# Last attention stage: transposes three units behind the scores, four row buffers, late normalising, rounding on ScalarE

## The chip, the cores and the metric

The kernel runs on one core of a Trainium2 chip. The metric is device time in microseconds (us), lower is better. The kernel before takes 2942.43 us, the median of three runs (2941.71 to 2944.08).

## The reference, cut to what matters

The program is three transformer blocks in float32 on 512 tokens of width 1024. The change is in the attention of the last block, where eight query heads of width 64 share two key heads. Each query attends to the keys at or before it, through two branches (selected blocks, and a window). With 512 tokens and sixteen blocks of 64 chosen from eight, every causal key is in both, so a branch is a causal softmax attention over up to 512 keys:

```python
s_sel = jnp.einsum('bqhgd,bhqkd->bhgqk', qc, kg).astype(f32) * scale
p_sel = masked_softmax(s_sel, (key_pos <= t[:, None])[:, :, None])
o_sel = jnp.einsum('bhgqk,bhqkd->bqhgd', p_sel.astype(vg.dtype), vg)
...
s_win = jnp.einsum('bqhgd,bkhd->bhgqk', qc, kwc).astype(f32) * scale
p_win = masked_softmax(s_win, wmask)
...
o = g[..., 0:1] * o_cmp + g[..., 1:2] * unchunk(o_sel) + g[..., 2:3] * unchunk(o_win)
return o.reshape(bsz, seq, ATTN_WIDTH) @ w_o
```

The third branch, o_cmp, attends to 16 compressed keys; its weights are ready when the stage begins. g are gates per query, head and branch.

## The kernel before

Each engine has its own hand-written program; semaphores join them, and an engine works through its program in order. Most of the time goes to large projections whose float32 operands are split into a rounded part and a rest (hi and lo), with three products each. They all record their matmuls at line 658 (the helper `mm`).

The stage of this change follows the projections of the last block. It goes over 32 units, `NSA_UNITS` (L559): four head pairs p, in each four query blocks i of 128 queries, in each two branches b. Unit (p, i, b) does both heads of the pair against (i+1)*128 keys, `nsa_width`. So in a pair the widths, in 128 keys, are 1, 1, 2, 2, 3, 3, 4, 4. I write unit 0 to 7 for the units of a pair, w1 to w4 for the widths.

A unit goes through these steps, and every engine has a loop over n, each iteration of which handles several units at different stages:

- PE (L1531 to L1591): scores(n), two matmuls into PSUM slot n % 2 (`nsa_scores`); turn(n-2), transposes of 128x128 tiles of normalised rows into PSUM slot 2, the only one for turned rows (`nsa_turn`, L1554); output(n-3), products of values and turned rows, added up in PSUM for the pair, in slot 4 or 5 (`nsa_output`). A turn waits for the normalised rows and for slot 2 to be drained. Output of a unit with b = 0 also adds the compressed branch.
- DVE (L2971 to L3004): on unit n the mask on the diagonal tile (L2988) and the row maximum (L2989); on unit n-1 a reciprocal of the sums (L2998), the gates (L2999) and the scaling of the rows (L3002). Ahead of these, when the last unit of a pair is four iterations back, the pair's output is rounded (L2980) and the rest is formed (L2981), for the projections that follow.
- ScalarE (ACT, L2058 to L2078): exp of unit n with its row sums (L2070), from the PSUM scores to row buffer `NP[n % 3]`; then the copy of the turned rows of unit n-2 out of slot 2 (L2077) to `NPT`, which output reads.

The statistics of a unit (maximum, sums, inverse) have two sets of columns, by n % 2. In iteration 5 ScalarE rounds and DVE splits three weight chunks that follow (L1644, L2206). After the loop PE waits until the outputs of pairs 2 and 3 are rounded, and starts the gate projections of the next stage.

Of the kernel before, what the change touches and what calls it, by code (L numbers as in the profile page):

```python
# [17 lines left out]
F32 = mybir.dt.float32  # L18
F32R = mybir.dt.float32r
I32 = mybir.dt.int32  # L20
ALU = mybir.AluOpType
# [3 lines left out]
P = 128  # L25
# [145 lines left out]
def build(nc, io, known):  # L171
# [6 lines left out]
    with ExitStack() as ctx:  # L178
# [32 lines left out]
        def const(name, rows=slice(0, P)):  # L211
            a, n = C_AT[name]
            return C[rows, a:a + n]
# [5 lines left out]
        def sem(name):  # L219
            return ctx.enter_context(nc.semaphore(name))  # L220
# [53 lines left out]
        rope_done = sem("rope_done")  # L274
        row_max = sem("row_max")
        rows_normalised = sem("rows_normalised")
        shared_key_spread = sem("shared_key_spread")
        condition_ready = sem("condition_ready")
        sines = sem("sines")
# [30 lines left out]
        def slot(key):  # L310
            return known.get(("job", key), (0, 1))[0]
# [42 lines left out]
        def part(buf, at, *dims):  # L354
            n = int(np.prod(dims))
            v = buf[:, at:at + n]
            if len(dims) == 1:
                return v
            names = "abcd"[:len(dims)]
            return v.rearrange(f"p ({' '.join(names)}) -> p {' '.join(names)}",  # L360
                               **dict(zip(names, dims)))
# [100 lines left out]
            return X[:, 2 * l + q // 2, S + P * (q % 2):S + P * (q % 2) + P]  # L462


        NP = part(Y, 8192, 3, 1024)
        NPT = (part(Y, 11264, 1024), part(Y, 13824, 1024))
        PC = part(Y, 12288, 4, 8, 16)
        PCT = part(Y, 12800, S)
# [128 lines left out]

        def nsa_stat(n):

            at = 8 * (n % 2)  # L600
            return stat[:, at:at + 2], stat[:, at + 2:at + 4], stat[:, at + 4:at + 6]

        def mod_columns(n):
# [52 lines left out]
        def _(pe):  # L656
# [888 lines left out]
            def nsa_turn(u, n):  # L1545
                key, i = (u, "turned"), u[2]
                take(key, 2)
                if turn(key) > 1:
                    pe.wait_ge(psum_drained[slot(key)], turn(key) - 1)
                pe.wait_ge(rows_normalised, value("rows_normalised", u))  # L1550
                for t in range(2):
                    for c in range(i + 1):
                        at = (t * (i + 1) + c) * P
                        ins = pe.transpose(PS[slot(key)][:, at:at + P],  # L1554
                                           NP[:, n % 3, t * S + c * P:t * S + c * P + P], const("ident"))
                ins.then_inc(psum_filled[slot(key)], 1)

            def nsa_output(u, n):
                _, p, i, b = u
                key = ("nsa_out", p)  # L1560
                if i == b == 0:
                    take(key, 4 + p % 2)
                    if turn(key) > 1:
                        pe.wait_ge(psum_drained[slot(key)], turn(key) - 1)
                outs = [PS[slot(key)][HD * t:HD * t + HD, i * P:(i + 1) * P] for t in range(2)]
                if b == 0:
                    for t in range(2):
                        mm(outs[t], VC[:, 2 * p + t, :], PCT[:, i * P:(i + 1) * P], True, False)
                pe.wait_ge(psum_drained[slot((u, "turned"))], turn((u, "turned")))
                for c in range(i + 1):  # L1570
                    for t in range(2):
                        at = (t * (i + 1) + c) * P
                        ins = mm(outs[t], (VSL, VWN)[b][:, c, (p // 2) * HD:(p // 2 + 1) * HD],
                                 NPT[n % 2][:, at:at + P], False, b == 1 and c == i)
                if i == 3 and b:
                    ins.then_inc(psum_filled[slot(key)], 1)

            pe.wait_ge(psum_drained[slot(("ksel", 1, "ms"))], turn(("ksel", 1, "ms")))
            for n in range(len(NSA_UNITS) + 3):
                if n < len(NSA_UNITS):  # L1580
                    nsa_scores(NSA_UNITS[n], n)
                if n == 1:
                    for key in (("vg_out", 0), ("vg_out", 1)):
                        pe.wait_ge(psum_drained[slot(key)], turn(key))
                    compressed_turned()
                if n == 3:
                    pe.wait_ge(psum_drained[slot(("cmp_turned",))], turn(("cmp_turned",)))
                if 2 <= n < len(NSA_UNITS) + 2:
                    nsa_turn(NSA_UNITS[n - 2], n - 2)
                if n >= 3:  # L1590
                    nsa_output(NSA_UNITS[n - 3], n - 3)  # L1591


            for p in range(2, 4):
# [23 lines left out]
        def _(act):  # L1618
# [6 lines left out]
            def copy_out(key, dst, rows=slice(0, P), lo=0, n=T, scale=1.0, func=ACT.Copy):  # L1625
                act.wait_ge(psum_filled[slot(key)], turn(key))
                ps = PS[slot(key)]
                act.activation(dst, ps[rows, lo:lo + n], func, scale=scale).then_inc(psum_drained[slot(key)], 1)  # L1628
# [426 lines left out]
            flat = PC[:].rearrange("p a b c -> p (a b c)")  # L2055
            act.activation(flat, flat, ACT.Exp).then_inc(cmp_exped, one("cmp_exped"))
            values_and_gates()
            for n in range(len(NSA_UNITS) + 2):  # L2058
                if n == 2:
                    copy_out(("cmp_turned",), PCT, n=S)  # L2060
                if n == 5:
                    for c in range(3):
                        more_weights(("in2", "vg", c))
                if n < len(NSA_UNITS):
                    u = NSA_UNITS[n]
                    key, w = (u, "scores"), nsa_width(u)
                    top, sums, _ = nsa_stat(n)
                    act.wait_ge(row_max, value("row_max", u))
                    for t in range(2):
                        ins = act.activation(NP[:, n % 3, t * S:t * S + w], PS[slot(key)][:, t * S:t * S + w],  # L2070
                                             ACT.Exp, bias=top[:, t:t + 1], accum_out=sums[:, t:t + 1])
                    ins.then_inc(psum_drained[slot(key)], 1)
                if n >= 2:
                    u = NSA_UNITS[n - 2]
                    key, w = (u, "turned"), nsa_width(u)
                    act.wait_ge(psum_filled[slot(key)], turn(key))
                    act.activation(NPT[n % 2][:, 0:2 * w], PS[slot(key)][:, 0:2 * w], ACT.Copy)\  # L2077
                        .then_inc(psum_drained[slot(key)], 1)  # L2078

            act.wait_ge(branches_split, value("branches_split"))  # L2080
# [82 lines left out]
        def _(dve):  # L2163
# [804 lines left out]
            tt(rows_, rows_, mx.unsqueeze(2).broadcast_to((P, 32, 16)), ALU.mult).then_inc(cmp_weights, one("cmp_weights"))  # L2968


            for n in range(len(NSA_UNITS) + 4):  # L2971
                if n == 5:
                    for c in range(3):
                        more_weights(("in2", "vg", c))
                if n >= 4 and NSA_UNITS[n - 4][2:] == (3, 1):
                    p = NSA_UNITS[n - 4][1]
                    key = ("nsa_out", p)
                    dve.wait_ge(psum_filled[slot(key)], turn(key))
                    hi, lo = (ONS[:, a, p, :] for a in range(2))
                    link(dve.tensor_copy(hi, PS[slot(key)]))  # L2980
                    tt(lo, PS[slot(key)], hi.bitcast(F32), ALU.subtract).then_inc(psum_drained[slot(key)], 1)  # L2981
                if n < len(NSA_UNITS):
                    u = NSA_UNITS[n]
                    key, w = (u, "scores"), nsa_width(u)
                    dve.wait_ge(psum_filled[slot(key)], turn(key))
                    both = PS[slot(key)].rearrange("p (t c) -> p t c", t=2)
                    diagonal = both[:, :, w - P:w]
                    link(tt(diagonal, diagonal, const("after").unsqueeze(1).broadcast_to((P, 2, P)), ALU.add))  # L2988
                    dve.tensor_reduce(nsa_stat(n)[0], both[:, :, 0:w], AX_X, ALU.max, negate=True)\  # L2989
                        .then_inc(row_max, one("row_max", u))  # L2990
                if 1 <= n <= len(NSA_UNITS):
                    u = NSA_UNITS[n - 1]
                    _, p, i, b = u
                    w = nsa_width(u)
                    _, sums, inverse = nsa_stat(n - 1)
                    dve.wait_ge(psum_drained[slot((u, "scores"))], turn((u, "scores")))
                    gates = GT[:, i, 6 * p:6 * p + 6].rearrange("p (t b) -> p t b", b=3)[:, :, 1 + b]
                    link(dve.reciprocal(inverse, sums))  # L2998
                    link(tt(inverse, inverse, gates, ALU.mult))  # L2999
                    for t in range(2):  # L3000
                        rows = NP[:, (n - 1) % 3, t * S:t * S + w]
                        ins = ts(rows, rows, inverse[:, t:t + 1], None, ALU.mult)  # L3002
                    ins.then_inc(rows_normalised, one("rows_normalised", u))


            for n, (src, dst) in enumerate(((U, US), (CX, CXS))):
# [237 lines left out]
```

## Time and profile before

| | us |
|---|---|
| median of three runs | 2942.43 |
| lowest, highest | 2941.71, 2944.08 |
| the profiled execution | 2946.5 |
| its span in the profile | 2944.6 |
| PE busy | 2826.3 (96%) |
| PE weight loads busy | 2313.4 (79%) |
| DVE busy | 1388.8 (47%) |
| ScalarE busy | 969.7 (33%) |
| the stage of the change, about | 2199 to 2302 |

The span is the time between first and last recorded instruction of that one execution; the profiled execution took 1.9 us more, and 4.1 us more than the median. PE is the engine that fills the span. Its matmuls are pipelined, so "busy" doesn't mean at its peak. In the timeline each row has its start, its duration, the engine and line, the operation with its shapes, and in brackets how long the engine had been idle and what ended it; rows of one line that follow on each other are merged with their count. The distance from start to start is what an instruction costs its engine; a duration includes a tail that overlaps the next.

### The profile page before, as it was taken

The page shows a single profiled execution, that of the slowest core. Times are in us where ns is not written, and L with a number is a line of the kernel's source. Part 1 is how long each engine was busy: PE and PEld are TensorE (multiplying, and loading weights), DVE is VectorE, ACT ScalarE, POOL GpSimd, SP SyncE. Part 2 cuts the span into 40 slices and gives each one's busy share as a digit, 9 for nine tenths or more (in the row PEclk, how much of TensorE's full clock was granted, in tenths as well). Part 3 has the DMA queues.
Part 4 walks back from the last instruction along what each step waited for, and adds up shares of the span by engine and source line. Part 5 has one row for each costly group of instructions (what it writes and reads, how often), then busy time and mean ns, then how long its engine had stood idle before and what let it go on. Part 6 is the DMA issues. An engine that isn't in the chain of part 4 may idle for free.

```text
span 2944.6 us, 43108 instructions
## 1 busy us (share of the span) xinstructions
PE 2826.3 (96%) x18438; PEld 2313.4 (79%) x18438; DVE 1388.8 (47%) x2453; ACT 969.7 (33%) x1561; POOL 62.8 (2%) x53
## 2 busy tenths in 40 slices
PE   7999999999999998999999999999997999999999
PEld 5876578888888887876788888887774788888887
DVE  3454553433233334326756637458477534443333
ACT  2144552422112224115635323332145322332222
POOL 2000000100000000000001002000000000000000
PEclk9989999999999999999999999999999999999999
DMA  6232101122332230110011332311220132322322
GB/s 261 87 99 73 41 13 46 58 101 104 116 124 101 103 113 29 62 60 22 1 58 61 105 108 86 115 44 58 86 83 22 58 100 93 94 79 86 108 95 85
DMA packets 67790, 238.53 MB, mean 81 GB/s; under 512 B 7440, under 2 KB 10640, under 8 KB 66960
## 3 DMA queue, kind: packets, MB, share of 16 engines
q1 hardware_dynamic: 67312, 234.20, 23.8%
q8 instruction: 147, 2.41, 0.3%
q10 hardware_dynamic: 288, 1.57, 0.1%
q14 instruction: 43, 0.35, 0.0%
HBM read 233.64 MB, written 2.10 MB: 80 GB/s over the span
## 4 chain that ended last, share of the span: by engine, by line
PE 90%; DVE 6%; ACT 2%; issue 1%; DMA 1%; SPq 0%; DVEq 0%; ACTq 0%
PE PSA L658 87%; PE PSA L964 2%; PE PSA L1244 1%; DVE WS L2206 1%; DMA Y<-in_early 1%; DVE stat L2989 1%; ACT Y L2070 1%; PE PSA L1554 0%; DVE HS L2376 0%; ACT Y L2077 0%; ACT WS L1644 0%; DVE PSA L2988 0%; ACT HS L1731 0%; DVE X L2314 0%; DVE X L2348 0%
## 5 line engine op out<-in xcount | busy, mean ns | idle before, releaser
L658 PE MATMUL PSA<-HS,WS 128*128 128x512 f32 (+1 forms) x6672 | 1354.8, 363 | 23.4 <-DVE HS L2376 12.8
L658 PEld LDWEIGHTS PSA<-HS,WS 128*128 128x128 f32 x6672 | 1127.5, 190 | 237.8 <-issue 34.7
L2206 DVE TENSOR_TENSOR WS<-W,WS 128x1024 fp32r<-128x1024 f32 (+2 forms) x318 | 364.1, 1147 | 608.0 <-ACT WS L1644 606.9
L1644 ACT ACTIVATE WS<-W 128x1024 fp32r<-128x1024 f32 (+2 forms) x318 | 313.8, 989 | 795.5 <-PE PSA L658 424.9
L658 PE MATMUL PSA<-YS,WS 128*128 128x512 f32 (+1 forms) x2232 | 471.1, 372 | 3.5 <-DVE YS L3021 3.5
L658 PEld LDWEIGHTS PSA<-YS,WS 128*128 128x128 f32 x2232 | 393.0, 189 | 79.4 <-DVE YS L3021 3.9
L658 PE MATMUL PSA<-Y 128*64 128x128 f32 (+8 forms) x2368 | 284.1, 341 | 18.3 <-ACT Y L1792 6.1
L658 PEld LDWEIGHTS PSA<-Y 128*64 128x64 f32 (+3 forms) x2368 | 174.1, 153 | 97.9 <-issue 70.3
L1628 ACT ACTIVATE Y<-PSA 128x512 f32<-128x512 f32 (+5 forms) x77 | 53.3, 699 | 250.7 <-PE PSA L658 250.7
L658 PE MATMUL PSA<-HS,YS 128*128 128x512 f32 (+1 forms) x696 | 127.9, 341 | 4.5 <-issue 4.1
L658 PEld LDWEIGHTS PSA<-HS,YS 128*128 128x128 f32 x696 | 107.6, 191 | 21.5 <-issue 7.3
L2521 DVE TENSOR_TENSOR Y<-Y,PSA 128x512 f32<-128x512 f32 (+1 forms) x66 | 51.2, 775 | 137.3 <-PE PSA L658 129.2
L658 PE MATMUL PSA<-WS,HS 128*128 128x512 f32 (+2 forms) x528 | 99.2, 351 | 5.1 <-DVE Y L2246 4.8
L1792 ACT ACTIVATE Y<-PSA,stat 128x768 f32<-128x768 f32 (+4 forms) x96 | 67.7, 706 | 105.4 <-DVE stat L2474 74.1
L658 PEld LDWEIGHTS PSA<-WS,HS 128*128 128x128 f32 x528 | 86.2, 197 | 18.3 <-issue 6.1
L658 PE MATMUL PSA<-YS,HS 128*128 128x256 f32 (+1 forms) x624 | 92.4, 303 | 2.4 <-DVE X L2270 1.2
L2493 DVE TENSOR_TENSOR YS<-Y,YS 128x512 fp32r<-128x512 f32 (+1 forms) x66 | 52.2, 791 | 82.6 <-ACT YS L1808 82.6
L658 PEld LDWEIGHTS PSA<-YS,HS 128*128 128x128 f32 x624 | 82.6, 190 | 9.0 <-issue 1.7
L2474 DVE TENSOR_REDUCE stat<-PSA 128x1 f32<-128x768 f32 (+4 forms) x96 | 67.9, 712 | 39.2 <-PE PSA L658 37.5
L2503 DVE SCALAR_TENSOR_TENSOR Y<-PSA,PR,Y 128x511 f32<-128x511 f32 x66 | 41.6, 658 | 91.6 <-ACT Y L1818 91.3
L1818 ACT ACTIVATE Y<-PSA,PR 128x768 f32<-128x768 f32 (+1 forms) x44 | 39.0, 886 | 134.2 <-PE PSA L658 134.1
L658 PE MATMUL PSA<-Y,C 128*32 128x64 f32 (+5 forms) x508 | 71.0, 309 | 4.8 <-DVE X L2314 3.0
(332 smaller groups left out, 2297.3 us busy)
## 6 DMA issues: line engine op xcount, KB each, us to landing
W<-in_weights SPq DMA_DIRECT2D x396, 512.0 KB, 3.5
Y<-in_early SPq DMA_DIRECT2D x4, 2048.0 KB, 19.8
W<-in_weights SPq DMA_DIRECT2D x24, 256.0 KB, 2.6
X<-in_x SPq DMA_DIRECT2D x4, 768.0 KB, 21.1
W<-in_weights SPq DMA_DIRECT2D x24, 128.0 KB, 2.1
Y<-in_ssm ACTq DMA_DIRECT2D x1, 1024.0 KB, 6.9
out<-X SPq DMA_DIRECT2D x1, 1024.0 KB, 4.6
C<-in_consts SPq DMA_DIRECT2D x1, 948.5 KB, 33.3
```

Source lines behind the costliest of these rows:

```text
L658: return pe.matmul(out, lhsT, rhs, start=first, stop=last)
L964: ins = pe.transpose(PAIR_T[:, (nk * t + c) * P:(nk * t + c + 1) * P], rows[:, c * P:(c + 1) * P], const("ident"))
L1244: ins = pe.transpose(PS[slot(key)][:, c * P:(c + 1) * P], P0D[:, n % 3, c * P:(c + 1) * P], const("ident"))
L1628: act.activation(dst, ps[rows, lo:lo + n], func, scale=scale).then_inc(psum_drained[slot(key)], 1)
L1644: act.activation(split_home(n)[:, 0, 0:f], W[:, c % W_RING, 0:f], ACT.Copy)\
L1792: act.activation(pair_rows(u, n, t)[:, 0:w], PS[slot(key)][:, 0:w], ACT.Exp, bias=top[:, t:t + 1], accum_out=sums[:, t:t + 1])\
L1818: act.activation(gc, ps[:, 0:n], ACT.Identity, scale=par("conv_w", f * 66 + 22 + m, 1), bias=par("conv_b", f * 22 + m, 1)).then_inc(gate_b ...
L2206: tt(home[:, 1, 0:f], W[:, c % W_RING, 0:f], home[:, 0, 0:f].bitcast(F32), ALU.subtract)\
L2474: ins = dve.tensor_reduce(pair_stat(n)[0][:, t:t + 1], ps[:, 0:k], AX_X, ALU.max, negate=True)
L2493: tt(a[:, 1, m - ms[0], :], GC[:, m % 3, 0:n], a[:, 0, m - ms[0], :].bitcast(F32), ALU.subtract).then_inc(activated, one("activated", (f, m)))
L2503: ins = stt(gc[:, lo + 1:lo + nn], ps[:, lo:lo + nn - 1], par("conv_w", f * 66 + m, 1), gc[:, lo + 1:lo + nn], ALU.mult, ALU.add)
L2521: tt(gc[:, 0:n], gc[:, 0:n], ps[:, 0:n], ALU.mult).then_inc(psum_drained[slot(("up", f, m))], 1)
```

## The change

PE: turn works on unit n-3 and output on unit n-4, so the loop has one iteration more. ScalarE: the copy of turned rows is of unit n-3; exp writes into one of four row buffers; and when the last unit of a pair is five iterations back, it first writes the rounded output of the pair. DVE: normalising works on unit n-2, and the two rounding instructions ahead of the mask go; in their place the rest is formed at the end of the iteration, after a wait for ScalarE's rounding. Statistics have three sets of columns. The fourth row buffer lies where nothing else is held at that time.

```diff
-        NP = part(Y, 8192, 3, 1024)
+        NP = [part(Y, at, 1024) for at in (8192, 9216, 10240, 14848)]
...
-            at = 8 * (n % 2)
+            at = 8 * (n % 3)
...
-            for n in range(len(NSA_UNITS) + 3):
+            for n in range(len(NSA_UNITS) + 4):
...
-                if n == 3:
+                if n == 4:
                     pe.wait_ge(psum_drained[slot(("cmp_turned",))], turn(("cmp_turned",)))
-                if 2 <= n < len(NSA_UNITS) + 2:
-                    nsa_turn(NSA_UNITS[n - 2], n - 2)
-                if n >= 3:
-                    nsa_output(NSA_UNITS[n - 3], n - 3)
+                if 3 <= n < len(NSA_UNITS) + 3:
+                    nsa_turn(NSA_UNITS[n - 3], n - 3)
+                if n >= 4:
+                    nsa_output(NSA_UNITS[n - 4], n - 4)
...
-            for n in range(len(NSA_UNITS) + 2):
+            for n in range(len(NSA_UNITS) + 5):
                 if n == 2:
                     copy_out(("cmp_turned",), PCT, n=S)
+                if n >= 5 and NSA_UNITS[n - 5][2:] == (3, 1):
+                    p = NSA_UNITS[n - 5][1]
+                    key = ("nsa_out", p)
+                    act.wait_ge(psum_filled[slot(key)], turn(key))
+                    act.activation(ONS[:, 0, p, :], PS[slot(key)], ACT.Copy)\
+                        .then_inc(heads_rounded, one("heads_rounded", p))
...
-                if n >= 2:
-                    u = NSA_UNITS[n - 2]
+                if 3 <= n < len(NSA_UNITS) + 3:
+                    u = NSA_UNITS[n - 3]
                     key, w = (u, "turned"), nsa_width(u)
                     act.wait_ge(psum_filled[slot(key)], turn(key))
-                    act.activation(NPT[n % 2][:, 0:2 * w], PS[slot(key)][:, 0:2 * w], ACT.Copy)\
+                    act.activation(NPT[(n - 3) % 2][:, 0:2 * w], PS[slot(key)][:, 0:2 * w], ACT.Copy)\
                         .then_inc(psum_drained[slot(key)], 1)
...
-            for n in range(len(NSA_UNITS) + 4):
+            for n in range(len(NSA_UNITS) + 5):
...
-                if n >= 4 and NSA_UNITS[n - 4][2:] == (3, 1):
-                    p = NSA_UNITS[n - 4][1]
-                    key = ("nsa_out", p)
-                    dve.wait_ge(psum_filled[slot(key)], turn(key))
-                    hi, lo = (ONS[:, a, p, :] for a in range(2))
-                    link(dve.tensor_copy(hi, PS[slot(key)]))
-                    tt(lo, PS[slot(key)], hi.bitcast(F32), ALU.subtract).then_inc(psum_drained[slot(key)], 1)
...
-                if 1 <= n <= len(NSA_UNITS):
-                    u = NSA_UNITS[n - 1]
+                if 2 <= n < len(NSA_UNITS) + 2:
+                    u = NSA_UNITS[n - 2]
...
+                if n >= 5 and NSA_UNITS[n - 5][2:] == (3, 1):
+                    p = NSA_UNITS[n - 5][1]
+                    key = ("nsa_out", p)
+                    hi, lo = (ONS[:, a, p, :] for a in range(2))
+                    dve.wait_ge(heads_rounded, value("heads_rounded", p))
+                    tt(lo, PS[slot(key)], hi.bitcast(F32), ALU.subtract).then_inc(psum_drained[slot(key)], 1)
```

## Rows read from the trace of the kernel before

**Rows 1.** Page, part 1: busy us, share of the span, instructions, by engine.
```profile
PE 2826.3 (96%) x18438; PEld 2313.4 (79%) x18438; DVE 1388.8 (47%) x2453; ACT 969.7 (33%) x1561; POOL 62.8 (2%) x53
```

**Rows 2.** Windows: busy us (instructions) of each engine, granted clock, DMA share, GB/s.
```profile
2240.00:2260.00 20.00, 16.66 (x158) 10.79 (x156) 15.55 (x43) 11.75 (x34) 0.00 (x0) 1.00 0.01 2
...
2219.00:2222.00 3.00, 2.64 (x16) 1.98 (x16) 2.19 (x5) 2.07 (x6) 0.00 (x0) 0.53 0.28 115
```

**Rows 3.** Waits in 2200:2300: who waited for whom, total us, times, longest.
```profile
PE PSA L1554 <- ACT Y L2077: 23.0, 20, 5.0
...
DVE PSA L2988 <- PE PSA L658: 14.7, 13, 2.1
...
DVE stat L2998 <- ACT Y L2070: 0.3, 1, 0.3
```

**Rows 4.** Timeline of a pair: start us, us, engine, line, operation, [idle <-releaser].
```profile
2232.58 0.43 DVE L2988 TENSOR_TENSOR PSA<-PSA,C 128x256 f32<-128x256 f32 x1 [1.22 <-PE PSA L658]
...
2233.65 0.15 DVE L2998 RECIPROCAL stat<-stat 128x2 f32<-128x2 f32 x1
...
2233.77 0.47 ACT L2070 ACTIVATE Y<-PSA,stat 128x256 f32<-128x256 f32 x1 [1.45 <-DVE stat L2989]
...
2234.43 0.68 DVE L2980 CAST YS<-PSA 128x512 fp32r<-128x512 f32 x1
...
2234.68 0.38 ACT L2077 ACTIVATE Y<-PSA 128x256 f32<-128x256 f32 x1
...
2235.15 0.69 DVE L2981 TENSOR_TENSOR YS<-PSA,YS 128x512 fp32r<-128x512 f32 x1
...
2235.76 0.42 DVE L2988 TENSOR_TENSOR PSA<-PSA,C 128x256 f32<-128x256 f32 x1
...
2237.74 0.42 DVE L2988 TENSOR_TENSOR PSA<-PSA,C 128x256 f32<-128x256 f32 x1
...
2239.08 0.15 DVE L2998 RECIPROCAL stat<-stat 128x2 f32<-128x2 f32 x1
...
2240.97 0.66 PE L1554 MATMUL PSA<-C,Y 128*128 128x128 f32 x4 [0.81 <-ACT Y L2077]
...
2241.55 1.93 PE L658 MATMUL PSA<-Y 128*64 128x128 f32 x16
...
2243.53 0.43 DVE L2988 TENSOR_TENSOR PSA<-PSA,C 128x256 f32<-128x256 f32 x1 [0.85 <-PE PSA L658]
...
2247.46 0.87 PE L1554 MATMUL PSA<-C,Y 128*128 128x128 f32 x6 [1.50 <-ACT Y L2077]
...
2248.26 1.52 PE L658 MATMUL PSA<-Y 128*64 128x128 f32 x20
...
2249.83 0.43 DVE L2988 TENSOR_TENSOR PSA<-PSA,C 128x256 f32<-128x256 f32 x1 [0.77 <-PE PSA L658]
...
2251.45 1.02 ACT L2077 ACTIVATE Y<-PSA 128x1024 f32<-128x1024 f32 x1
...
2252.53 1.09 PE L1554 MATMUL PSA<-C,Y 128*128 128x128 f32 x8
...
2253.55 1.95 PE L658 MATMUL PSA<-Y 128*64 128x128 f32 x24
...
2254.79 0.30 PEld L658 LDWEIGHTS PSA<-Y 64*128 64x128 f32 x4 [0.17 <-issue]
...
2255.54 0.43 DVE L2988 TENSOR_TENSOR PSA<-PSA,C 128x256 f32<-128x256 f32 x1 [1.39 <-PE PSA L658]
```

**Rows 5.** Timeline, fill and drain of the attention stage.
```profile
2208.56 0.43 DVE L2988 TENSOR_TENSOR PSA<-PSA,C 128x256 f32<-128x256 f32 x1 [1.91 <-PE PSA L658]
...
2219.36 1.54 PE L1554 MATMUL PSA<-C,Y 128*128 128x128 f32 x6 [5.04 <-ACT Y L2077]
...
2296.05 1.09 PE L1554 MATMUL PSA<-C,Y 128*128 128x128 f32 x8 [0.75 <-ACT Y L2077]
...
2301.60 0.69 DVE L2980 CAST YS<-PSA 128x512 fp32r<-128x512 f32 x1 [5.00 <-PE PSA L658]
```

More of the change, by code:

```diff
@@ L276, in build @@
         rows_normalised = sem("rows_normalised")
+        heads_rounded = sem("heads_rounded")
         shared_key_spread = sem("shared_key_spread")
@@ L1554, in nsa_turn @@
                         ins = pe.transpose(PS[slot(key)][:, at:at + P],
-                                           NP[:, n % 3, t * S + c * P:t * S + c * P + P], const("ident"))
+                                           NP[n % 4][:, t * S + c * P:t * S + c * P + P], const("ident"))
                 ins.then_inc(psum_filled[slot(key)], 1)
@@ L2069, in _ @@
                     for t in range(2):
-                        ins = act.activation(NP[:, n % 3, t * S:t * S + w], PS[slot(key)][:, t * S:t * S + w],
+                        ins = act.activation(NP[n % 4][:, t * S:t * S + w], PS[slot(key)][:, t * S:t * S + w],
                                              ACT.Exp, bias=top[:, t:t + 1], accum_out=sums[:, t:t + 1])
                     ins.then_inc(psum_drained[slot(key)], 1)
-                if n >= 2:
-                    u = NSA_UNITS[n - 2]
+                if 3 <= n < len(NSA_UNITS) + 3:
+                    u = NSA_UNITS[n - 3]
                     key, w = (u, "turned"), nsa_width(u)
                     act.wait_ge(psum_filled[slot(key)], turn(key))
-                    act.activation(NPT[n % 2][:, 0:2 * w], PS[slot(key)][:, 0:2 * w], ACT.Copy)\
+                    act.activation(NPT[(n - 3) % 2][:, 0:2 * w], PS[slot(key)][:, 0:2 * w], ACT.Copy)\
                         .then_inc(psum_drained[slot(key)], 1)
@@ L2990, in _ @@
                         .then_inc(row_max, one("row_max", u))
-                if 1 <= n <= len(NSA_UNITS):
-                    u = NSA_UNITS[n - 1]
+                if 2 <= n < len(NSA_UNITS) + 2:
+                    u = NSA_UNITS[n - 2]
                     _, p, i, b = u
                     w = nsa_width(u)
-                    _, sums, inverse = nsa_stat(n - 1)
+                    _, sums, inverse = nsa_stat(n - 2)
                     dve.wait_ge(psum_drained[slot((u, "scores"))], turn((u, "scores")))
@@ L3000, in _ @@
                     for t in range(2):
-                        rows = NP[:, (n - 1) % 3, t * S:t * S + w]
+                        rows = NP[(n - 2) % 4][:, t * S:t * S + w]
                         ins = ts(rows, rows, inverse[:, t:t + 1], None, ALU.mult)
                     ins.then_inc(rows_normalised, one("rows_normalised", u))
+                if n >= 5 and NSA_UNITS[n - 5][2:] == (3, 1):
[4 more added lines that the diff above has]
+                    tt(lo, PS[slot(key)], hi.bitcast(F32), ALU.subtract).then_inc(psum_drained[slot(key)], 1)
             for n, (src, dst) in enumerate(((U, US), (CX, CXS))):
```

## The prediction

> **What bounds the kernel now.** I began with the page: PE is busy for 96% of the span, the other engines for under half [rows 1]. So only a stretch in which PE idles has anything to give. The change touches one such stretch, the last attention, between about 2199 and 2302 us. There, in a 20 us window of its steady part, PE is busy 16.7 us, DVE 15.6 and ACT 11.8, at a granted clock of 1.00: nobody is full [rows 2]. I then asked who waits for whom in 100 us of it. PE waits 23.0 us, all of it for ScalarE's copy of the turned rows (L2077). DVE waits 14.7 us for PE's scores. Two lines are telling. DVE's normalising (L2998) waited for ScalarE's exponentials for 0.3 us, once; and no row has PE waiting for DVE's normalised rows [rows 3]. The slack that the change adds lies at those two places.
>
> So what makes PE wait? In iteration n PE does scores(n), turn(n-2), output(n-3). ScalarE does exp(n), then copy(n-2), in that order. There is one PSUM buffer for turned rows, so the next turn waits for the copy, the copy stands behind exp(n) in ScalarE's queue, exp(n) waits for DVE's mask and maximum of n, and these for scores(n). The trace shows it: the turn at 2247.46 came after 1.50 us of idle PE, ended by L2077 [rows 4]. The loop goes scores(n), mask and maximum, exp(n), copy, next turn and output, scores(n+2).
>
> **The period of a head pair now.** A pair is eight units, of widths 1, 1, 2, 2, 3, 3, 4, 4 (times 128 keys). The mask of its third unit starts at 2232.58 and, a pair later, at 2255.54: 22.96 us. The chain through it, start to start [rows 4]: mask(2) to mask(3) 3.18, in which lie mask and maximum 1.07, normalising 0.78 and the two rounding steps 1.33; mask(3) to mask(4) 1.98 on DVE; mask(4) to the turn at 2240.97 3.23; to mask(6) 2.56; to the turn at 2247.46 3.93; to mask(8) 2.37; to the turn at 2252.53 2.70; to mask(10) 3.01. Sum 22.96. Only 5.16 of it is DVE's own queue, with the rounding; the rest is the loop.
>
> **The change, part by part.**
>
> Turn and output one iteration later. PE does turn(n-3) and output(n-4), ScalarE exp(n) and then copy(n-3). The copy is still behind exp(n), the next turn still needs that copy, and there is still one PSUM buffer. The loop has the same links; only the widths beside each other shift by one unit. Taken alone, the loop moves over two iterations at a time, so it is two interleaved chains, of even and odd n. The links of a chain are turn, output, scores to mask, mask to exp, exp, copy; with the sizes below, the four loops of odd n after the change take 5.06, 5.55, 5.16 and 6.49, 22.3 in all, and those of even n 21.4. Before, the same links lie the other way about, with the same two sums. So 22.3 is a floor that neither version goes under.
>
> Normalising two units late. DVE's work is the same and its order within an iteration too. The wait that goes is the 0.3 us, once [rows 3]; below zero it can't be, as the same instructions run.
>
> Fourth row buffer, third set of statistics. No instruction is added, and no row shows a wait on either: nothing.
>
> Rounding. DVE loses the cast and keeps the subtraction. The cast at 2234.43 to the subtraction at 2235.15 is 0.72, the subtraction to the next mask 0.61 [rows 4]. ScalarE gains a copy of 128x512 from PSUM, which I price by the cast, 0.68; ScalarE's own copies of 256 and 1024 columns (0.38 and 1.02) bound it. It is issued ahead of exp of unit 4 of the next pair, and behind it in ScalarE's queue stand that exp and a copy, for which PE waits. Its cover is the scores, mask and maximum of that unit, which come after the output it rounds: about 0.97+1.45 = 2.4 us from scores to exp. It costs nothing; with the cover gone, 0.7 per pair. The subtraction now stands ahead of mask(5), where it costs all of its 0.61 if DVE is late there.
>
> The new period, with the same links. (w is a width. Turn to output: 1.02 for w4, 0.80 for w3, 0.58 for w2, from which I step down to 0.37 for w1. Output to scores: 20 matmuls take 1.24, so 16 about 1.03, 12 about 0.81. Scores to mask: 0.75 for w2, 0.97 for w3 between w2 and w4. Scores of w1 to the next turn: 0.41, stepped down from 0.63 for w2, at most the 0.6 of a stretch in which it also waited.) [rows 4]
> - Turn of unit 5 to turn of unit 6: now PE's own queue, 0.80+1.03+0.41 = 2.24.
> - On to the turn of unit 0: turn 1.02, output 0.81, scores to mask 0.76, mask to exp 1.19, exp 0.91, the w4 copy and the step to PE 1.07 = 5.76.
> - On to mask(4) of the next pair: 0.37+1.03+0.97 = 2.37.
> - mask(4) to mask(5), DVE's queue: mask and maximum 1.34 (2237.74 to 2239.08), normalising 0.92, subtraction 0.61 = 2.87. Scores(5) would allow it after 2.2, so DVE is late and the 0.61 counts nearly in full.
> - mask(5) to turn of unit 3: as mask(4) to turn today, 3.23.
> - On to the turn of unit 5: as 2240.97 to 2247.46 today, 6.49.
>
> Sum 22.96: the same period as now. The removed cast and normalising links (5.16 between mask(2) and mask(4)) leave the chain, and 2.87 plus a heavier w4 copy, paired with w2 units, come in. With 0.05 of error on each of a dozen links I keep 22.3 (the floor) to 23.3 for it. Over three steady pairs that is -2.0 to +1.0 us.
>
> Fill and drain. At the start DVE waited 1.91 us before mask(4), because PE had output(0) and turn(1) to do ahead of its scores [rows 5]. With outputs an iteration later that shrinks, and following the steps on, the units of the first pair come 1.8 to 2.4 us sooner, and later ones stay so. The drain is an iteration longer and gives it back: the turn of unit 29 starts at about 2294.2 (unit 13's at 2248.3 by the same steps, and two periods), its 0.80 and an output of 1.03 take PE to 2296.06, where the turn of unit 30 starts. Before it started at 2296.05 [rows 5]. From there the path is the old one. In a half-clock stretch of the fill (granted 0.53 for 2219 to 2222 [rows 2]) the sizes may differ; I allow 1 us either way. At the very end, where the cast starts at 2301.60 after 5.00 us of idle DVE [rows 5], ScalarE's copy stands for it, between ScalarE's 0.6 for 512 columns (between its 0.38 and 1.02) and the cast's 0.68: -0.1.
>
> Sum: 3 x 0 + 0 - 0.1 = -0.1 us. The profiled execution took 2946.5 against a median of 2942.43 (0.14% more). On its own scale it becomes 2946.4, on that of the median **2942.3**.
>
> The Trainium skill (Perfetto Trace Analysis, Identifying Performance Opportunities) says that the same gap repeating in a stretch can mean too little SBUF or PSUM for the next tile. The gap repeats here, and a reader might take the fourth row buffer for its cure; that would be rival A. The same page (Optimizing Tensor Performance, Matmuls) wants independent groups rotated through PSUM banks, and the trace puts the shortage there: the wait ends with the copy that empties the one turned buffer.
>
> **The rivals.**
> A, the depth breaks the loop: if turns were held by normalised rows, not by the copy, PE would stop waiting and the fuller of PE and DVE would bind. DVE's queue per pair is masks and maxima 9.6 (1.07 for w2 and 1.34 for w3, so 0.80, 1.07, 1.34, 1.61, each twice), normalising 7.9 (0.78, 0.92, 1.05, 1.19, each twice) and a subtraction of 0.6: 18.1 us. The gain is 4.8 for each of three pairs, 14.5 in all: 2927.9. For it: PE's 23 us of waits. Against: no row of that wait names DVE. 7%.
> B, the loop falls to its floor: the subtraction at mask(5) is hidden after all or the links are a little shorter. 0.7 for three pairs, and 0.3: 2940.0. It decides if DVE waits for PE at mask(5). 20%.
> C, slower: after a wait PE's granted clock drops, as in 2219 to 2222 (0.53 [rows 2]), inside later pairs too, since the work is differently bunched. Price: the turn of a w3 unit took 1.54 there [rows 5] against 0.87, so an iteration's 0.87+1.52 of PE work [rows 4] takes about 1.8 us more; once in each of the four pairs gives 7.2: 2949.5. It decides from idle stretches of PE longer than the 1.50 us that is the longest in the steady pair, towards the 5.04 before 2219.36 [rows 5]. 4%.
> D, it doesn't do what it says, for instance ScalarE's new copy isn't hidden: +0.7 for three pairs, 2944.4. 9%.
> The forecast has 60%.
>
> **How the numbers follow.** The range takes in B and D with a microsecond of scatter (the runs shown span 2.4 us) and leaves A and C out: 2938.8 to 2945.2. A measurement of this kernel can tell about 0.2%, 5.9 us, from no change. Faster by that is A, with a little of B: 8%. Slower is C: 4%. The rest, 88%, is within it.
>
> **What would show it.** Right: in the second and third pair masks of the same unit stand 22.9 to 23.0 us apart; PE's waits at the turns are still 20 us or more and still end with the L2077 copies; DVE waits less before mask(5) and more elsewhere; ScalarE's rounding ends before the maximum it would delay; the first masks of w4 come about 2 us sooner, and the stage ends within 1 us of 2301.6. Wrong: a period under 22, or PE's waits falling by half (A); a granted clock below 1.00 after 2225 (C); exp of unit 4 starting when the rounding ends (D).

## The result, and the profile after

The changed kernel takes 2947.64 us (median of 21 runs, 2945.01 to 2951.93) against 2941.70 for the kernel before (21 runs beside it). The ratio is 1.0018, 95% interval 1.0012 to 1.0024: slower by 5.3 us (the medians differ by 5.9). That is still within the 0.2% that I had named as "no change", but outside the range, 2.4 us above its upper end. A second set gave 2948.22 and 1.0017 (1.0008 to 1.0027).

The profiled execution took 2947.28 us, its span 2945.4. That span hides the loss: the stage began 5 us earlier there than in the profile before (first mask at 2194.92, against 2199.93), for reasons that lie ahead of it, and ended at the same time (PE starts on the next projections at 2303.24, before at 2303.12). So the stage has to be read by itself. I cut it at the masks of unit 2 of pairs 2, 3 and 4 (the masks of iterations 10, 18 and 26). The view is the windows of each kernel: length, busy time and instructions of PE, weight loads, DVE, ACT, POOL, then the granted clock, DMA share and GB/s. The rows are the fill with pair 1, a steady pair, another, and the rest with the drain. The kernel before:

```profile
2199.93:2232.58 32.65, 22.65 (x161) 13.82 (x162) 23.02 (x61) 19.05 (x53) 0.00 (x0) 0.84 0.14 49
2232.58:2255.54 22.96, 18.36 (x169) 11.70 (x170) 18.38 (x50) 13.76 (x40) 0.00 (x0) 1.00 0.00 1
2255.54:2278.51 22.97, 18.38 (x169) 11.71 (x170) 18.38 (x50) 13.76 (x40) 0.00 (x0) 1.00 0.01 1
2278.51:2303.12 24.61, 17.82 (x173) 11.58 (x173) 17.53 (x45) 12.36 (x32) 0.00 (x0) 1.00 0.00 1
```

The changed kernel, in the same four parts:

```profile
2194.92:2227.50 32.58, 22.31 (x132) 12.91 (x132) 22.12 (x56) 17.95 (x52) 0.00 (x0) 0.74 0.14 49
2227.50:2250.45 22.95, 18.39 (x168) 11.71 (x168) 17.76 (x50) 14.26 (x42) 0.00 (x0) 1.00 0.00 1
2250.45:2274.96 24.51, 19.96 (x168) 12.97 (x168) 17.75 (x49) 14.25 (x42) 0.00 (x0) 0.93 0.01 1
2274.96:2303.24 28.28, 21.57 (x200) 14.81 (x201) 16.92 (x47) 14.67 (x36) 0.00 (x0) 0.94 0.00 1
```

At full clock a pair takes 22.95 us, the 22.96 of the forecast and of before. What differs is the granted clock. In the fill it is 0.74 instead of 0.84, and the fill takes as long as before with 132 PE instructions instead of 161, where 1.8 to 2.4 us less had been forecast. In pair 3 and in the drain it is 0.93 and 0.94 instead of 1.00. The stage lasts 108.32 us instead of 103.19: 5.13 more. That one pair of executions comes so near the 5.3 us of the ratio is in part chance, as the drops of the clock differ between executions (below).

Who waits for whom (waits, window 2200 to 2302 of the changed kernel; total us, times, longest), beside [rows 3]:

```profile
PE PSA L1555 <- ACT Y L2084: 20.0, 21, 5.5
DVE PSA L2988 <- PE PSA L659: 19.5, 17, 3.1
...
PE PSA L1555 <- DVE Y L3002: 3.3, 2, 2.3
```

L2084 is ScalarE's copy, L2077 its exp, L2066 its new rounding, L3009 DVE's subtraction. PE still waits 20.0 us for the copies. The places where it stands idle are the point (timeline, changed kernel; start, duration, engine, line, idle and what ended it):

```profile
2212.66 1.12 PE L1555 MATMUL PSA<-C,Y 128*128 128x128 f32 x4 [5.48 <-ACT Y L2084]
2213.71 3.55 PE L659 MATMUL PSA<-Y 128*64 128x128 f32 x16
...
2241.91 0.87 PE L1555 MATMUL PSA<-C,Y 128*128 128x128 f32 x6 [0.26 <-ACT Y L2084]
2242.71 1.08 PE L659 MATMUL PSA<-Y 128*64 128x128 f32 x12
2245.62 0.87 PE L1555 MATMUL PSA<-C,Y 128*128 128x128 f32 x6 [1.83 <-ACT Y L2084]
...
2268.56 1.46 PE L1555 MATMUL PSA<-C,Y 128*128 128x128 f32 x6 [1.82 <-ACT Y L2084]
2269.95 2.50 PE L659 MATMUL PSA<-Y 128*64 128x128 f32 x20
...
2293.08 1.54 PE L1555 MATMUL PSA<-C,Y 128*128 128x128 f32 x6 [2.25 <-DVE Y L3002]
```

The turn of unit 5 now comes after 1.83 us of idle PE, where the longest wait of a pair was 1.50 before [rows 4]. In pair 2 it ran at full clock (0.87 for six transposes); in pair 3, after the same wait, at half (1.46, and 2.50 for what took 1.52). In the drain it is 2.25 us, then 1.54. That wait ended with DVE's normalised rows and not with a copy; with early normalising (e8_norm1, below) the same wait was 2.18 us and ended with the copy, so by itself the late normalising costs next to nothing there.

The rounding went as forecast (timeline, changed kernel):

```profile
2233.04 0.43 DVE L2988 TENSOR_TENSOR PSA<-PSA,C 128x256 f32<-128x256 f32 x1 [0.34 <-PE PSA L659]
...
2233.13 0.60 ACT L2066 ACTIVATE YS<-PSA 128x512 fp32r<-128x512 f32 x1
...
2235.30 0.68 DVE L3009 TENSOR_TENSOR YS<-PSA,YS 128x512 fp32r<-128x512 f32 x1
2235.90 0.42 DVE L2988 TENSOR_TENSOR PSA<-PSA,C 128x256 f32<-128x256 f32 x1
```

ScalarE's copy (0.60) ends at 2233.73, while DVE takes the maximum, 0.8 us ahead of the exp at 2234.50, and the subtraction delays the next mask by 0.60.

### The profile page after: what moved, and what is told of

Read it like the earlier page. It is cut to its first block, busy times and chain, and to the rows that moved or that the text cites. A ratio compares the mean times of both kernels' runs of the same rounds, so it can differ in the third digit from the quotient of the medians.

```text
span 2945.4 us, 43108 instructions
## 1 busy us (share of the span) xinstructions
PE 2827.0 (96%) x18438; PEld 2315.2 (79%) x18438; DVE 1386.7 (47%) x2449; ACT 971.7 (33%) x1565; POOL 62.6 (2%) x53
## 4 chain that ended last, share of the span: by engine, by line
PE 90%; DVE 6%; ACT 2%; issue 1%; DMA 1%; SPq 0%; DVEq 0%; ACTq 0%
PE PSA L659 87%; PE PSA L965 2%; PE PSA L1245 1%; DVE WS L2213 1%; DMA Y<-in_early 1%; PE PSA L1555 1%; DVE stat L2989 1%; ACT Y L2077 0%; DVE HS L2383 0%; ACT WS L1645 0%; ACT Y L2084 0%; DVE PSA L2988 0%; ACT HS L1732 0%; DVE X L2321 0%; DVE X L2355 0%
## 5 line engine op out<-in xcount | busy, mean ns | idle before, releaser
L659 PE MATMUL PSA<-Y 128*64 128x128 f32 (+9 forms) x2368 | 286.7, 344 | 18.4 <-ACT Y L1793 6.1
L659 PEld LDWEIGHTS PSA<-WS,HS 128*128 128x128 f32 x528 | 86.3, 197 | 18.4 <-issue 6.1
```

The source lines that it names most:

```text
L659: return pe.matmul(out, lhsT, rhs, start=first, stop=last)
```

## The experiments

Three theories. Clock: the deeper order is worth nothing by its links, and the 5 us are PE work at half clock, after stretches in which the new order leaves PE with little to do. Rounding: moving it to ScalarE costs them. Depth: the links of the deeper order cost them, and the clock only scatters it. A fourth claim, of the queue, is the forecast's own: PE waits because ScalarE's copy stands behind exp.

Each run reports its mean granted clock over the whole kernel. As a kernel has it differently from one execution to the next, I give the mean over the timed runs. Within the 33 runs of the kernel before in the first set it goes with the time: 2940.7 us on average at 0.985 (14 runs), 2944.2 at 0.984 (8), 2949.8 at 0.981 (3), about 2 us for each 0.001. "Period" is that of a pair at full clock, from mask to mask as above.

| kernel | median us | ratio to before (95%) | mean clock | period |
|---|---|---|---|---|
| before, three sets (33, 29, 29 runs) | 2942.06, 2942.99, 2942.48 | 1 | 0.9842, 0.9842, 0.9841 | 22.96 |
| changed (21 runs) | 2947.64 | 1.0018 (1.0012 to 1.0024) | 0.9823 | 22.95 |
| e9_after_again, changed | 2948.22 | 1.0017 (1.0008 to 1.0027) | 0.9818 | 22.94 |
| e1_fill_after | 2947.39 | 1.0018 (1.0009 to 1.0027) | 0.9821 | 22.95 |
| e10_stall_after | 2942.15 | 1.0003 (0.9994 to 1.0013) | 0.9843 | 22.94 |
| e5_fill_more | 2942.06 | 0.9998 (0.9989 to 1.0006) | 0.9848 | 22.95 |
| e11_stall_before | 2943.65 | 0.9997 (0.9988 to 1.0006) | 0.9845 | 22.97 |
| e3_depth_only | 2951.57 | 1.0032 (1.0022 to 1.0043) | 0.9808 | 23.24 |
| e4_round_only | 2942.35 | 0.9998 (0.9989 to 1.0007) | 0.9835 | 22.43 |
| e8_norm1 | 2944.36 | 1.0005 (0.9996 to 1.0014) | 0.9822 | 22.94 |
| e2_copyfirst_after | 2936.08 | 0.9975 (0.9966 to 0.9983) | 0.9836 | 20.71 |
| e6_copyfirst_before | 2937.23 | 0.9980 (0.9971 to 0.9988) | 0.9828 | 21.10 |
| e7_copyfirst_norm1 | 2928.34 | 0.9949 (0.9937 to 0.9961) | 0.9840 | 19.53 |
| e12_best_stall | 2927.55 | 0.9948 (0.9935 to 0.9961) | 0.9848 | 19.54 |

**Is it the clock?** Matmuls that nobody reads, placed in PE's waits of the changed kernel (cut):

```diff
+            def nsa_fill(n):
+                cur = (n - 4) // 8
...
+                for _ in range({6: 1, 0: 3}[n % 8]):
+                    mm(PS[4 + (cur + 1) % 2][:, 0:256], QN[:, 0, 0:P], QN[:, 0, 0:256], True, True)
...
                 if n < len(NSA_UNITS):
                     nsa_scores(NSA_UNITS[n], n)
...
+                nsa_fill(n)
                 if 3 <= n < len(NSA_UNITS) + 3:
                     nsa_turn(NSA_UNITS[n - 3], n - 3)
```

> The changed kernel, with matmuls on PE whose result nobody reads (into the free output bank: one of 256 columns where n mod 8 is 6, three where it is 0, about 0.3 us each), in the waits that were 0.98 and 1.83 us in it. Nothing of the computation changes. Clock theory (the 5 us are PE work done at half clock after thin stretches in late pairs and the fill): granted clock stays 1.00 in pairs 2 to 4, the spread of the runs shrinks, and the time comes back to 2942 to 2944. Rival (the deeper order itself costs it, by its links): nothing given back, 2947 to 2950, as PE only gets more to do.

2947.39 us, mean clock 0.9821: nothing given back. By its expectation the rival had it. Pairs 2 and 3 ran at 1.00 in its profile (22.95 and 22.94 us), the drain at 0.94. Each unread matmul costs PE more than I had said: four add 2.1 us of busy time to a pair (20.5 instead of 18.4), 0.53 us each, as two instructions of the trace. And this kernel fills mainly waits inside the pairs. Into the stall of iteration 6 (5.48 us of idle PE in the changed kernel, while ScalarE and DVE round and split three weight chunks) it puts one, which leaves 4.85 us, and the drain stays as it was. The next one covers these too, by the counts per iteration:

```diff
-                for _ in range({6: 1, 0: 3}[n % 8]):
+                count = {6: 8, 8: 3, 14: 1, 16: 3, 22: 1, 24: 3, 30: 1, 32: 5, 33: 2}.get(n, 0)
...
+                for _ in range(count):
```

> As the first filler kernel (changed kernel, unread matmuls of 256 columns into the free output bank), but also where it left PE idle: eight at the stall of iteration 6 that the weight splitting makes, five and two in the drain (iterations 32 and 33), where PE had been idle for 2.25 us. Clock theory: PE's mean time at half clock over the timed runs comes down from 104 us towards the 93 of the kernel before, and the median to 2941 to 2944. Rival (the loss is in the links of the deeper order, the clock only scatters it): 2946 to 2949 again.

2942.06 us, mean clock 0.9848: 89 us at half clock (twice 1 - 0.9848, times 2942), less than the 93 of the kernel before. The whole loss is gone, as far as the interval tells, though PE has more to do and every other engine runs what it ran. The depth theory can't give that. Its windows, in the same four parts:

```profile
2193.21:2222.94 29.73, 25.32 (x154) 15.33 (x154) 22.14 (x57) 17.95 (x52) 0.00 (x0) 0.83 0.16 54
2222.94:2245.89 22.95, 20.52 (x176) 13.07 (x176) 17.75 (x50) 14.25 (x42) 0.00 (x0) 1.00 0.00 1
2245.89:2268.84 22.95, 20.52 (x176) 13.07 (x176) 17.75 (x49) 14.25 (x42) 0.00 (x0) 1.00 0.01 1
2268.84:2296.68 27.84, 24.02 (x217) 16.50 (x217) 16.93 (x47) 14.66 (x36) 0.00 (x0) 1.00 0.01 1
```

**Where in the stage?** Only the counts {6: 8, 8: 3}, so in the fill alone, in the changed kernel and, as a control, in the kernel before. With them ran the changed kernel itself.

> The changed kernel with the unread matmuls in the fill alone: eight at iteration 6, three at iteration 8; none in pairs 2 to 4 or the drain. It splits the 5 us. If they lie mostly in the fill: 2942 to 2944. If mostly in the later pairs and the drain: 2945 to 2948.

> The kernel before with the same unread matmuls at iterations 6 and 8. If the fill's half-clock stretch costs it as it costs the changed one, it gains too: 2938 to 2941. If the fillers bring the changed kernel back only because the change made it worse, the kernel before keeps its 2942 to 2943.

> The changed kernel itself, beside the kernel before and the two controls of this set. Clock theory: mean time at half clock 10 to 12 us above that of the kernel before, median 5 us above it (2946 to 2949), and a second profile in which late pairs or the drain show half-clock stretches, at other places than in the first.

Eleven matmuls in the fill bring the changed kernel from 2948.22 to 2942.15 in the same set, mean clock from 0.9818 to 0.9843. So most of the loss lies in the fill; the interval, up to 1.0013, leaves room for a rest elsewhere. The windows of e10_stall_after show the fill at 28.82 us instead of 32.58, and what it leaves alone, a drop in pair 2 this time and one in the drain:

```profile
2197.71:2226.53 28.82, 24.05 (x154) 14.78 (x154) 22.12 (x57) 17.95 (x52) 0.00 (x0) 0.88 0.16 55
2226.53:2250.98 24.45, 19.91 (x168) 12.94 (x168) 17.75 (x49) 14.24 (x42) 0.00 (x0) 0.93 0.00 1
2250.98:2273.92 22.94, 18.39 (x168) 11.72 (x168) 17.75 (x49) 14.26 (x42) 0.00 (x0) 1.00 0.01 1
2273.92:2302.41 28.49, 21.78 (x200) 14.86 (x201) 16.92 (x47) 14.67 (x36) 0.00 (x0) 0.94 0.00 1
```

Inside the fill, from the mask of iteration 6 to that of 7: the kernel before, the changed kernel, e1, e10, and e11; and the last two rows from the mask of 8 to that of 9, the changed kernel and e10:

```profile
2218.52:2223.39 4.87, 4.03 (x19) 2.50 (x20) 2.64 (x8) 2.93 (x8) 0.00 (x0) 0.65 0.27 109
2211.68:2217.31 5.63, 4.65 (x21) 2.49 (x22) 2.64 (x8) 2.86 (x8) 0.00 (x0) 0.50 0.27 101
2211.11:2216.73 5.62, 4.64 (x21) 2.48 (x22) 2.63 (x7) 2.85 (x8) 0.00 (x0) 0.50 0.29 116
2214.23:2217.78 3.55, 2.52 (x20) 1.36 (x20) 2.63 (x8) 2.75 (x8) 0.00 (x0) 1.00 0.43 171
2216.68:2220.09 3.41, 2.52 (x18) 1.36 (x18) 2.63 (x7) 2.48 (x8) 0.00 (x0) 1.00 0.66 216
...
2219.97:2225.04 5.07, 3.80 (x27) 3.13 (x28) 1.96 (x7) 2.72 (x8) 0.00 (x0) 0.66 0.01 3
2220.43:2224.07 3.64, 3.25 (x32) 2.34 (x31) 1.97 (x8) 2.73 (x8) 0.00 (x0) 1.00 0.00 0
```

The work after the stall ran at half clock in the changed kernel. In e10, with eight unread matmuls in the stall, it ran at 1.00 and took 2.1 us less; in e5, with the same eight, at 0.80 and 1.3 us less (4.30 us); one matmul there (e1) changed nothing. The profiles of e9, e3 and e8, all with the later turns, agree with the changed kernel (5.63, 5.62 and 5.49 us at 0.50 or 0.51), and e4, with the old depths, agrees with the kernel before (4.99 us at 0.66). In the fill e1 has the same three matmuls at iteration 8 and seven fewer at the stall, and over its timed runs it gave nothing back. That points at the stall as the place.

The kernel before gains nothing that can be measured (2943.65, ratio 0.9997), against the 2938 to 2941 that I gave for the case of an equal cost. But it did have something there: the same stretch took 4.87 us without the matmuls and 3.41 with them, its fill 32.65 and 31.20 us. Its interval would also hold such a gain of 1.4 us. What the control shows is that these matmuls don't take 5 us off any kernel; why the gain seen in the profile doesn't show in its timed runs is open.

A drop in a pair is worth 1.5 us (24.45 against 22.94). In this profile it was in pair 2, in that of the changed kernel in pair 3, though both run the same instructions there. The repeat of the changed kernel had it in pair 3 again, with the drain; there I had expected other places. The clock came out lower, as expected: 0.9818 against 0.9841, some 13.5 us more at half clock (twice the difference, times 2948), a little above the 10 to 12 forecast.

**Which part of the change?** The rounding back on DVE in the changed kernel (its two instructions ahead of the mask, five units back), and the rounding alone moved in the kernel before (ScalarE's copy and DVE's subtraction, four units back). The first, cut:

```diff
-                    act.activation(ONS[:, 0, p, :], PS[slot(key)], ACT.Copy)\
-                        .then_inc(heads_rounded, one("heads_rounded", p))
...
+                    link(dve.tensor_copy(hi, PS[slot(key)]))
+                    tt(lo, PS[slot(key)], hi.bitcast(F32), ALU.subtract).then_inc(psum_drained[slot(key)], 1)
```

> The changed kernel with both rounding steps back on DVE, ahead of the mask, five units back. Clock theory: the thin stretch before the turn of unit 5 is still there, so the loss stays: 2945 to 2949, steady period 22.9 to 23.6. Rival (moving the rounding to ScalarE costs the 5 us): 2941 to 2943.

> The kernel before with only the rounding moved: ScalarE rounds, DVE forms the rest at the end of the iteration, four units back. Depths and buffers as before. Clock theory: the widths beside each other are as before, so no new thin stretch, 2940 to 2943, period 22.3 to 23.0. Rival (moving the rounding costs it): 2945 to 2948.

The depth with the rounding on DVE is the slowest kernel of all (2951.57, mean clock 0.9808), above what either theory said; the rounding alone is the kernel before (2942.35). So the rounding theory falls: the later turns, outputs and normalising make the loss, and the moved rounding takes 4 us off it. By its period of 23.24 the links explain 0.9 us of e3's loss over three pairs. Its trace also contradicts what I had expected of it: PE waits 1.23 us before the turn of unit 5, not 1.83, and the longest wait of its pair is 1.78, before the turn of unit 2. In e4 the period is 22.43, at the forecast's floor of 22.3, which is 1.6 us less over three periods, and yet its median is that of before; its mean clock is 0.9835 instead of 0.9842. The gain by the links may have been given back as clock. This is not shown: the interval (0.9989 to 1.0007) would also hold the 1.6 us.

DVE normalising unit n-1 in the changed kernel, as before the change:

```diff
-                if 2 <= n < len(NSA_UNITS) + 2:
-                    u = NSA_UNITS[n - 2]
+                if 1 <= n <= len(NSA_UNITS):
+                    u = NSA_UNITS[n - 1]
```

> The changed kernel with DVE normalising unit n-1 in iteration n as before, turns still three behind. If late normalising brings nothing, as the old trace says (0.3 us of waits for exp): the same as the changed kernel, 2946 to 2949. If it costs or brings something: outside that by more than 2 us.

2944.36 us, lower than expected; period 22.94. Its interval (0.9996 to 1.0014) overlaps that of the changed kernel, and its mean clock is the same low 0.9822. So late normalising may cost some 3 us (2947.64 against 2944.36 by the medians, 2948.3 against 2945.6 by the means) or nothing: this stays open. That it shortens no period is shown.

**Is it the order in ScalarE's queue?** In the changed kernel, the copy of turned rows ahead of exp:

```diff
+                if 3 <= n < len(NSA_UNITS) + 3:
+                    u = NSA_UNITS[n - 3]
...
+                    act.activation(NPT[(n - 3) % 2][:, 0:2 * w], PS[slot(key)][:, 0:2 * w], ACT.Copy)\
+                        .then_inc(psum_drained[slot(key)], 1)
                 if n < len(NSA_UNITS):
                     u = NSA_UNITS[n]
                     key, w = (u, "scores"), nsa_width(u)
...
-                if 3 <= n < len(NSA_UNITS) + 3:
-                    u = NSA_UNITS[n - 3]
```

> The changed kernel with ScalarE's copy of turned rows ahead of exp in its iteration; all else the same. Queue theory (PE's waits come from the copy standing behind exp): PE's waits for L2084 in 2200 to 2300 fall from 20 us to under 8, the period of a pair falls from 22.95 to 18 to 20, and the time to 2928 to 2937. Rival (the single PSUM buffer binds whatever the order): period 22 to 23, no change, 2945 to 2948.

2936.08 us, faster than both kernels, with the same instructions and the same single PSUM buffer. The period falls to 20.71, a little above what I expected. Its waits (window 2201 to 2295; L2075 is the copy here):

```profile
PE PSA L1555 <- DVE Y L3002: 14.6, 15, 4.9
...
PE PSA L1555 <- ACT Y L2075: 0.3, 1, 0.3
```

The 20.0 us for the copies are gone, and DVE's normalised rows are late in their place. Two kernels follow from that: the same swap in the kernel before, and the swap with DVE normalising unit n-1.

> The kernel before with ScalarE's copy ahead of exp, at the old depths. Queue theory with shallow depth: the turn of unit n-2 is then held by DVE's normalising of it, which stands behind mask and maximum of n-1, and the copy waits for that turn ahead of exp(n): a period of 21 to 24 us, 2936 to 2946. If the depth brings nothing once the order is right: the same 2936 as the copy-first changed kernel. If the depth is what makes the order pay: 2940 or more.

> The changed kernel with the copy ahead of exp, and DVE normalising unit n-1 in iteration n, as before the change. In the copy-first run PE waited 14.6 us for normalised rows (L3002), of two iterations ago, so this should take that wait away: PE's waits for L3002 under 4 us, the steady period 18.5 to 20 us (20.7 in the copy-first run), and 2928 to 2934. Rival (DVE then waits for exp instead, as much): 20.5 to 21 us and 2935 to 2938.

The swap in the kernel before gives 2937.23 and a period of 21.10, with PE waiting 14.8 us for normalised rows. Once the order is right, the change as a whole thus brings 0.4 us per pair, and the two medians can't be told apart. With early normalising the deeper order pays: 2928.34 us, ratio 0.9949 (0.9937 to 0.9961), period 19.53 to 19.55. The kernel with the swap alone (21.10) normalises early too, so the remaining 1.6 us per pair come from the later turns and outputs together with the moved rounding (0.5 by itself in e4); no run parts these two here. Its windows (from the mask of unit 2 of pair 2, a pair and another), and its wait for the copy, with none for L3002 left in the list:

```profile
2224.13:2243.66 19.53, 18.36 (x169) 11.74 (x170) 17.51 (x49) 14.27 (x42) 0.00 (x0) 1.00 0.00 1
2243.66:2263.21 19.55, 18.37 (x169) 11.73 (x170) 17.52 (x50) 14.28 (x42) 0.00 (x0) 1.00 0.01 2
```
```profile
PE PSA L1555 <- ACT Y L2075: 3.7, 7, 1.0
```

PE is busy 18.4 of 19.5 us: near the end of what this stage can give.

> The copy-first kernel that normalises unit n-1 (2928.3), with eight unread matmuls at iteration 6. The stall there still drops the clock in its profile. Clock theory: 1 to 3 us off, 2925 to 2928. Rival (the stall is shorter there and the fillers only delay PE): 2928 to 2931.

2927.55 us: in the expected range, but by its interval not to be told from e7.

## Why the prediction was wrong

The step that failed is the clock term of the sum: 1 us either way, around zero, for the fill, and everything beyond it left to rival C, at 4% and outside the range. In its place the runs showed a loss of 5 to 6 us, most of it in the fill, by PE's work at half clock.

The bound was read rightly. PE waited for ScalarE's copies, the copies stood behind exp, and the change left that as it was: 20.0 us of such waits after, 23.0 before. The swap of two blocks in ScalarE's program shows the mechanism.

The sum of the links was right: period 22.95 for a forecast of 22.96. So were the 0.60 of the subtraction, the hidden rounding, and fill and drain apart from the clock. In the fill the mask of iteration 6 stood 16.76 us behind the first mask instead of 18.59, 1.8 us sooner as forecast. In the drain, PE's 0.80 and 1.03 took 1.47 and 1.72 at half clock (2293.08 to 2294.55 to 2296.27); without that the last part would be 26.9 us instead of 28.28, and the forecast had 24.61 plus the 2.4 given back, 27.0. With full clock after the stall the two kernels come out alike: the fill of e10, two periods and that drain make 28.8 + 22.9 + 22.9 + 26.9 = 101.5 us, and e11's stage took 101.74.

The clock was named as the way to a slower kernel, and C's sign, a granted clock below 1.00 after 2225, came true (0.93 and 0.94). But it had 4%, was priced as one drop of 1.8 us in each pair, and the fill had 1 us either way. Two things in this were wrong.

First, C's condition was never worked out. It "decides from idle stretches of PE longer than the 1.50 us", and how long they would be follows from the widths beside each other, which the change shifts. In the kernel before the turns of units 4 and 5 are:

```profile
2243.44 0.88 PE L1554 MATMUL PSA<-C,Y 128*128 128x128 f32 x6
2244.25 1.72 PE L658 MATMUL PSA<-Y 128*64 128x128 f32 x12
2247.46 0.87 PE L1554 MATMUL PSA<-C,Y 128*128 128x128 f32 x6 [1.50 <-ACT Y L2077]
```

Between them stand an output of w2 and scores of w4, 1.72 us; after the change it is the same output and scores of w1, 1.08 us (2242.71), while DVE and ScalarE work on w4 rows. The distance shrinks from 4.02 to 3.71 us and the idle part grows from 1.50 to 1.83. By the links this costs nothing. That it is what lets the clock fall in a pair is argued, not shown: the clock fell in one pair and not in the other after the same wait, e1 filled that wait and gave nothing back over its timed runs, and e3, the slowest kernel, has no wait so long in its steady pair. One drop cost 1.5 us there.

Second, the fill. I counted the later output there as a gain of 2.4 us on the path. It also leaves PE with 132 instructions instead of 161 up to the same mask, around a stall of 5 us, and the granted clock over that part went from 0.84 to 0.74: 0.50 behind the stall, where it had been 0.65, and 0.66 two masks later. In the profile, what was forecast as a gain of 2.4 became 0.1. The whole account of the 5.13 us there: 2.3 of gain lost in the fill, 1.5 in pair 3, 1.4 in the drain, against a forecast of -0.1. Over the timed runs, fillers in the fill alone took 6.1 us off the median and 4.8 off the mean (2948.7 to 2943.9), so the fill is the largest part. Why the same stall costs the changed kernel more than the kernel before is not shown beyond the fewer instructions around it.

The likeliest case (a period that doesn't move) was right as a mechanism. The range was too narrow on the slow side: with C's own price of 7.2 us and a fair chance it would have held 2947.6.

## What to carry to other kernels

When a software pipeline is made deeper, first ask what ends the wait, and whether its place in its engine's queue changes. Here a fourth row buffer and one more unit of depth left the period at 22.95 us, and putting the copy ahead of exp brought it to 20.7, with early normalising to 19.5. And where PE waits, work out not only the period but the longest piece of idle time and how much PE does around it, and hold that against the stretches in which the trace before shows a lower granted clock. Here the period was forecast to 0.01 us, and the work around one stall in the fill decided the sign.

## What the runs showed of the hardware

The granted clock fell to half (1.2 GHz instead of 2.4) after stretches whose longest single wait was 1.82 us, in one pair and not in the other of one execution, with the same instructions at the same distances. The two profiles of the changed kernel have it in pair 3, that of e10_stall_after, with the same instructions from there on, in pair 2. Mean granted clocks over many runs told the kernels apart (0.9842 against 0.9823 and 0.9818) where single profiles did not: the profiled executions had 0.983 before and 0.984 after.

Work that nobody reads made a kernel faster: eleven matmuls, 2948.22 to 2942.15 us. Removed work gave no gain that could be measured: DVE's 0.72 us less per pair in e4_round_only shortened the period by 0.5, and the median was 2942.35 beside 2942.06.
